# A hybrid attention/convolution layer on eight cores: w_down in tiles, scores ahead of products, projection groups in halves, row loads behind weights

### What is the reference?

```
mod = silu(c) @ W_ada + b_ada            # six vectors: shift, scale, gate, twice
h   = RMSNorm(x) * (1 + scale1) + shift1
p   = h @ W_in                           # q, k, v (8 heads of 64), forget logits, x_in, B, C
A   = forgetting attention: softmax(q.k/8 + F[t] - F[s]), causal; q, k RMS-normed per head
B   = B * causal_dwconv3(C * x_in)
x   = x + gate1 * (concat(A, B) @ W_out)
h2  = RMSNorm(x) * (1 + scale2) + shift2
u   = causal_dwconv3(h2 @ W_up)          # 2 x 2816 channels
x   = x + gate2 * ((silu(u_gate) * u_val) @ W_down)
```

### What does the change do?

Six edits:

1. w_down comes as 22 tiles, one or two behind each of the first 19 panels that are fetched at `si`; unit `wdn` goes.
2. In each attention step `s` of item n + 2 stands ahead of `p` of item n.
3. Each projection group and each half of an output tile is cut in two units of four matmuls, `("h", u)` and `u`, with half the weight each; `cv` becomes `cx`, `cc`, `cb`, and `o` becomes `oa` and `o`. So attention units can stand between the halves.
4. VectorE copies a q/k bank as soon as it is written, and ScalarE squares the copy.
5. SyncE waits ahead of each of the loads of row tiles 2 to 7 for a weight to land.
6. PSUM banks, waits and counts follow the new units.

```diff
@@ attention_units
     for n, i in enumerate(mine):
-        out.append((("p", i), 0.45))
         if n + 2 < len(mine):
             out.append((("s", mine[n + 2]), 0.45))
+        out.append((("p", i), 0.45))
...
+def group(u):
+
+    return [("h", u), u]
...
     for j in range(4):
-        main.append([("cv", tc, j)] + ([("fin", tc, prev)] if prev is not None else []))
+        main.append(group(("cx", tc, j)) + ([("fin", tc, prev)] if prev is not None else [])
+                    + group(("cc", tc, j)) + group(("cb", tc, j)))
...
-    weight = {"v": 1.7, "fg": 1.7, "qk": 1.7, "fin": 0.2, "cv": 5.2}
     out = []
     for n, us in enumerate(main):
-        out += [(u, weight[u[0]]) for u in us]
+        out += [(u, 0.2 if u[0] == "fin" else 0.85) for u in us]
...
+    def out_tile(t):
+        return [(u, 0.85) for u in group(("oa", t)) + group(("o", t))]
+
+    outs += out_tile(0) + out_tile(1)
     for t in range(12):
         if t < 8:
             outs.append((("na", 16 + t), 0.0))
         if t + 2 < 12:
-            outs.append((("o", t + 2), 3.4))
+            outs += out_tile(t + 2)
...
-            if idx == 6:
-                seq.append(("wdn",))
@@ TensorE
+                elif u[0] == "h":
+                    projection(u[1], range(0, 4))
+                elif u[0] in ("v", "fg", "qk", "cx", "cc", "cb"):
+                    projection(u, range(4, 8)).then_inc(s["pe_" + u[0]], 1)
+                elif u[0] in ("oa", "o"):
+                    projection(u, range(4, 8)).then_inc(s["pe_o"], 1)
...
                     if u[0] == "ya" and g == 0:
                         if hf == 0:
-                            pe.wait_ge(s["d_wdn"], 16)
+                            pe.wait_ge(s["d_wdn"], 16 * NJ)
@@ ScalarE
                 elif u[0] == "qk":
                     k = N[u]
-                    act.wait_ge(s["pe_qk"], k)
+                    act.wait_ge(s["v_qc"], k)
                     if k > 2:
                         act.wait_ge(s["pe_ss"], k - 2)
                         act.wait_ge(s["a_sq"], k - 2)
-                    act.activation(out=SQ[k % 2], in_=bank(BANK[u]), func=AF.Square).then_inc(s["a_sq"], 1)
+                    act.activation(out=SQ[k % 2], in_=QC[k % 2], func=AF.Square).then_inc(s["a_sq"], 1)
@@ VectorE
                 elif u[0] == "qk":
                     k = N[u]
-                    dve.wait_ge(s["a_sq"], k)
+                    dve.wait_ge(s["pe_qk"], k)
                     if k > 2:
                         sem, val = fin_read(k - 2)
                         dve.wait_ge(s[sem], val)
@@ GpSimd
-                elif u[0] == "wdn":
-                    pool.wait_ge(s["pe_a"], len(ITEMS))
-                    pool.wait_ge(s["pe_s"], len(ITEMS))
-                    pool.dma_start(out=WDN, in_=Dm["w_down"]).then_inc(s["d_wdn"], 16)
...
                     if idx + 3 < 2 * NJ:
                         pool.wait_ge(s["pe_u"], 2 * idx + 2)
                         up_panel(idx + 3)
+                    if idx == 0:
+
+                        pool.wait_ge(s["pe_a"], len(ITEMS))
+                        pool.wait_ge(s["pe_s"], len(ITEMS))
+                    if idx < NJ - 3:
+                        for j in range(idx * NJ // (NJ - 3), (idx + 1) * NJ // (NJ - 3)):
+                            pool.dma_start(out=WDN[:, j, :], in_=Dm["w_down"][:, j, :]).then_inc(s["d_wdn"], 16)
@@ SyncE
                     t = u[1]
                     sp.wait_ge(s["v_xn"], t + 1)
                     sp.wait_ge(s["a_ssq"], t + 1)
+                    if t < 6:
+
+                        sp.wait_ge(s[("d_ada6", "d_ada7", "d_wk", "d_wc0", "d_wc2", "d_wc3")[t]], 16)
                     sp.dma_start(out=X[t % 2], in_=Dm["x"][rows(t + 2), :]).then_inc(s["d_x%d" % (t % 2)], 16)
```

More of the change, by code:

```diff
@@ L427, in freed, with projection @@
                     pe.wait_ge(s[sem], val)
+            def projection(u, part):
+                first = part[0] == 0
+                tc = u[1] // 4 if u[0] in ("v", "oa", "o") else u[1]
+                if first:
+                    if u[0] == "v":
+                        if u[1] == 0:
+                            pe.wait_ge(s["d_wv"], 16)
+                        pe.wait_ge(s["v_ev"], n_ev(u[1]))
+                        if u[1] in (1, 2, 3):
+                            pe.wait_ge(s["a_ev"], 8 * ((u[1] + 1) // 2))
+                    elif u[0] == "qk" and tc == 0 and u[2] == 4:
+                        pe.wait_ge(s["d_wk"], 16)
+                    elif u[0] == "qk" and tc == 0 and u[2] == 0:
+                        pe.wait_ge(s["d_wq"], 16)
+                    elif u[0] == "cx" and tc == 0:
+                        pe.wait_ge(s["d_wc%d" % u[2]], 16)
+                    elif u[0] in ("oa", "o"):
+                        pe.wait_ge(s["p_fold"], 8)
+                        pe.wait_ge(s["v_norm"], 8 * (tc + 1))
+                        pe.wait_ge(s["p_cv"], 4 * (tc + 1))
+                    freed(u)
+                for kc in part:
+                    if u[0] == "v":
+                        lhs, rhs = HT[tc % 2][:, kc, (u[1] % 4) * 128:(u[1] % 4 + 1) * 128], WV[:, kc, 0:512]
+                    elif u[0] == "fg":
+                        lhs, rhs = WV[:, kc, 512:640], HT[tc % 2][:, kc, :]
+                    elif u[0] == "qk":
+                        n = u[2] % 4
+                        lhs, rhs = (WQ if u[2] < 4 else WK)[:, kc, n * 128:(n + 1) * 128], HT[tc % 2][:, kc, :]
+                    elif u[0] in ("cx", "cc", "cb"):
+                        n = ("cx", "cc", "cb").index(u[0])
+                        lhs, rhs = WC[u[2]][:, kc, n * 128:(n + 1) * 128], HT[tc % 2][:, kc, :]
+                    else:
+                        nh, cols = (0 if u[0] == "oa" else 1), slice((u[1] % 4) * 128, (u[1] % 4 + 1) * 128)
+                        lhs = ATT[tc][:, kc, cols] if kc < 4 else CONV[tc][:, kc - 4, cols]
+                        rhs = WOUTG[kc][:, nh * 512:(nh + 1) * 512]
+                    ins = pe.matmul(bank(BANK[u]), lhs, rhs, start=kc == 0, stop=kc == 7)
+                return ins
             for u in SEQ:
@@ L543, in tensor_program @@
                     ins.then_inc(s["pe_a"], 1)
-                elif u[0] == "o":
-                    t = u[1]
-                    tc, t4 = divmod(t, 4)
-                    cols = slice(t4 * 128, (t4 + 1) * 128)
-                    pe.wait_ge(s["p_fold"], 8)
-                    pe.wait_ge(s["v_norm"], 8 * (tc + 1))
-                    pe.wait_ge(s["p_cv"], 4 * (tc + 1))
-                    for nh in range(2):
-                        freed((u, nh))
-                        for kc in range(8):
-                            lhs = ATT[tc][:, kc, cols] if kc < 4 else CONV[tc][:, kc - 4, cols]
-                            ins = pe.matmul(bank(BANK[u, nh]), lhs, WOUTG[kc][:, nh * 512:(nh + 1) * 512],
-                                            start=kc == 0, stop=kc == 7)
-                        ins.then_inc(s["pe_o"], 1)
                 elif u[0] == "u":
```

75 lines of the change are left out of this document (36 added, 39 removed).

### What does the profiler show before the change?

How to read it: one execution, slowest core, us unless ns; L and a number is a source line. 1 busy time by engine, 2 the same in 40 slices (tenths; PEclk the granted TensorE clock), 3 DMA queues, 4 the chain that set the end, 5 groups by cost and what they waited for, 6 DMA issues and landing times.

```text
span 1090.5 us, 15036 instructions; the slowest of 8 cores (1075.8 to 1090.5 us)
## 1 busy us (share of the span) xinstructions
PE 887.3 (81%) x4426; PEld 401.5 (37%) x4512; DVE 575.8 (53%) x886; ACT 464.1 (43%) x686; POOL 203.2 (19%) x268
## 2 busy tenths in 40 slices
PE   1397877677768886868889933999999999989998
PEld 1243333233333332333334411444444444434443
DVE  4568435544354424333426840778584677767432
ACT  2345345466557665657543420444420444434100
POOL 3041142024104540001001120222000122322000
PEclk9999889799999999999999976999999999999999
DMA  9993322233101110423635587344252434433142
GB/s 186 202 187 92 69 59 58 59 72 55 22 18 50 47 51 13 146 104 93 169 99 179 109 144 126 63 76 76 61 213 93 96 59 78 77 59 59 32 145 94
DMA packets 26415, 100.59 MB, mean 92 GB/s; under 512 B 2912, under 2 KB 4192, under 8 KB 25696
## 3 DMA queue, kind: packets, MB, share of 16 engines
q0 software_dynamic: 11072, 47.98, 26.3%
q1 hardware_dynamic: 15264, 51.64, 14.0%
HBM read 129.75 MB, written 16.78 MB: 134 GB/s over the span
## 4 chain that ended last, share of the span: by engine, by line
PE 58%; DMA 14%; ACT 9%; issue 9%; DVE 7%; POOL 3%; ACTq 1%; DVEq 0%; POOLq 0%; SPq 0%
PE ps L572 21%; PE ps L589 13%; DMA arena<-w_up 9%; PE ps L493 5%; PE ps L555 4%; ACT arena L674 4%; DMA arena<-w_v 4%; PE ps L541 4%; PE ps L479 3%; PE ps L525 3%; PE ps L461 3%; DVE arena L770 2%; ACT arena L703 1%; DVE arena L807 1%; POOL arena L983 1%
## 5 line engine op out<-in xcount | busy, mean ns | idle before, releaser
L572 PE MATMUL ps<-arena 128*128 128x512 bf16 x1379 | 309.9, 382 | 44.5 <-DMA arena<-w_up 42.6
L572 PEld LDWEIGHTS ps<-arena 128*128 128x128 bf16 x1408 | 137.3, 98 | 215.3 <-issue 56.6
L674 ACT ACTIVATE arena<-ps 128x1024 bf16<-128x1024 f32 (+2 forms) x160 | 138.6, 894 | 92.1 <-PE ps L525 74.8
L894 DVE SCALAR_TENSOR_TENSOR arena<-ps,arena 128x1023 f32<-128x1023 f32 x88 | 112.5, 1279 | 112.6 <-ACT arena L703 72.4
L703 ACT ACTIVATE arena<-ps,arena 128x1024 f32<-128x1024 f32 x88 | 97.5, 1111 | 131.5 <-PE ps L572 73.7
L589 PE MATMUL ps<-arena 128*128 128x512 bf16 x689 | 152.5, 379 | 0.8
L541 PE MATMUL ps<-arena 128*128 128x512 bf16 (+3 forms) x314 | 85.5, 352 | 51.0 <-ACT arena L674 28.3
L897 DVE SCALAR_TENSOR_TENSOR arena<-ps,arena 128x1022 f32<-128x1022 f32 x88 | 112.7, 1281 | 10.2 <-DVE arena L894 1.4
L589 PEld LDWEIGHTS ps<-arena 128*128 128x128 bf16 x704 | 68.5, 98 | 81.3
L493 PE MATMUL ps<-arena 128*128 128x512 bf16 x373 | 89.1, 392 | 8.3 <-DVE arena L770 3.8
L525 PE MATMUL ps<-arena 128*128 128x512 bf16 (+3 forms) x312 | 84.2, 351 | 6.0 <-DVE arena L774 4.0
(11 more groups left out here) (91 smaller groups left out, 826.6 us busy)
## 6 DMA issues: line engine op xcount, KB each, us to landing
arena<-w_up POOLq DMA_DIRECT2D x44, 512.0 KB, 5.5
arena<-x SPq DMA_DIRECT2D x32, 512.0 KB, 4.5
arena<-w_ada POOLq DMA_DIRECT2D x24, 512.0 KB, 7.4
arena<-x1d SPq DMA_DIRECT2D x24, 512.0 KB, 4.2
x1d<-arena SPq DMA_DIRECT2D x16, 512.0 KB, 3.5
out<-arena SPq DMA_DIRECT2D x16, 512.0 KB, 3.0
arena<-w_down POOLq DMA_DIRECT2D x1, 5632.0 KB, 39.0
arena<-w_out SPq DMA_DIRECT2D x8, 512.0 KB, 3.6
```

Of the source, the lines that this page charges most:

```text
L572: ins = pe.matmul(P[:, t2 * 512:(t2 + 1) * 512], UPAN[idx % 3][:, kc, gv * 128:(gv + 1) * 128], H2T[kc][:, hf * 1024 + t2 * 512:hf * 1024 ...
L674: act.activation(out=PT[i % 3][:, 0:width], in_=bank(BANK[u], 2)[:, 0:width], func=AF.Exp).then_inc(s["a_p"], 1)
L894: dve.scalar_tensor_tensor(out=ac[:, 1:1024], in0=P[:, 0:1023], scalar=pk["fcw"][:, 3 * cc + 1:3 * cc + 2], in1=ac[:, 1:1024], op0=ALU.mul ...
```

### How long did it take before?

| | |
|---|---|
| time, median of 3 runs | 1093.06 us (1089.74 to 1094.71) |
| the profiled execution | 1092.12 us; span of its slowest core (6) 1090.5 us |
| spans of the eight cores | 1075.8 to 1090.5 us |
| granted TensorE clock, mean | 0.954 to 0.960 |
| busy, share of the span | TensorE 81%, VectorE 53%, ScalarE 43%, GpSimd 19% |

### Did it help?

Change in run time: -3.0%.

The changed kernel took 1059.31 us in the median of 4 runs (1056.68 to 1061.75), the kernel before 1091.97 us beside it. The ratio is 0.970, 95% interval 0.967 to 0.973. The forecast was 1050 us, with a range of 1029 to 1078. The total is where it was expected, but by luck: two of its four terms were far off and cancelled each other.

What follows compares the result with a forecast made beforehand. TensorE was taken to bound the kernel where it is fed, with idle time at the start, in attention and at 628 us. The sum was 1092.1 - 36 + 19 - 25 + 0 = 1050 us, range 1029 to 1078.

Steps and rivals of the forecast that it cites:

- the hole at 628 us: Before the up-projection, TensorE waits 33.5 us for a w_up panel queued behind the single w_down transfer.
- the attention's waits: Probabilities-times-values products wait 28.3 us for ScalarE's exp and 22.3 us for GpSimd's mask, 50.6 us in all.
- the start: The first projection matmul starts at 49.8 us, when w_v has come.
- Part 1: w_down in 22 tiles behind w_up panels: the wait and its lowered clock go, gain 36 us, from 0 to 36.
- Rival C: In the up-projection each transfer pays its landing by itself, TensorE loses 29 us of the gain: 1079 us; chance 0.05.
- Part 2: Row tiles 2 to 7 sent later: tile 4 delays the evictions and first projection to 69.2 us, 19 us lost.
- Rival A: At the start the later rows cost nothing, because tile 4 comes in time: 1031 us; chance 0.07.
- Part 3: In attention, scores ahead and groups in halves: gain 25 us, half of 50.6 us of waits; range 8 to 42.
- Rival B: The new attention order brings nothing, idle time moves to the scores or evictions: 1075 us; chance 0.15.
- Part 4: q/k copied, then squared: earlier bank release and the square's new wait taken as even, 0 us, from -8 to +12.
- 2.8 each where TensorE needs about 2: First group of rows: round of copy, square, sum, activations and products takes 5.6 us for every second k group.
- Rival D: The square behind the copy delays ScalarE's exps, product waits don't shrink, TensorE stalls at 32 q/k groups: 1116 us; chance 0.05.

Runs made afterwards that it cites:

- the kernel with the order altered: The changed kernel with ScalarE's square before VectorE's copy, row-tile waits kept, evictions of tiles 0 to 3 ahead of tile 4's normalization; ratio 0.925 to the kernel before.
- both undone: The changed kernel without the late row tiles and without the copy ahead of the square; ratio 0.913 to the kernel before.
- Whole groups with the scores first: As both undone, but projection groups and output tiles in one piece again, scores still ahead; ratio 0.939 to the kernel before.
- half groups with the product first: As both undone, but the product again ahead of the scores, groups still cut in halves; ratio 0.933 to the kernel before.

### Why was the prediction right in its total, and where it failed?

**What bounds the kernel** was read rightly: the hole at 628 us, the attention's waits, the start.

**Part 1, -36.** Measured -35.2 in its section and -34.5 alone. The tiles are covered as worked out. Rival C, the landings that don't overlap, is out: 20 panels and the 22 tiles were issued and landed in a stretch in which TensorE idled for 0.6 us of 168. The Trainium skill ("DMA: Bandwidth & Descriptors", Anatomy of one DMA) gives each transfer a fixed 2.0 us beside its bytes. The 18 panels and 20 tiles issued from 606.6 us on had all landed by 735.6 at the latest (the last panel's issue at 722.0 us and the longest landing of one, 13.6; the last tile's at 720.7 and 13.9), within 129 us; by that page's figures, one after the other, they would be an estimated 143 us (18 x 4.4 + 20 x 3.2). So the fixed part does not add in full from one transfer to the next; no run here shows how much of it does.

**Part 2, +19.** Measured +19.9 at the first projection and 17 us in the whole kernel. Each step on the path that the prediction followed held: w_k's landing, the landing of tile 4 beside w_c, the order on ScalarE and VectorE. Rival A is out, and the kernel with the order altered shows the mechanism. It shows too what the prediction left out: tile 3 is late as well, so that without tile 4 in front the start would still have been 12.6 us late.

**Part 3, -25.** The failed step is the factor of one half: it was 58.5 us, the difference between before and both undone in the attention section. I had taken the waits of L541 as the upper end and half of them as the value, "since the other idle time has other causes, some of which will show up in the freed time". Hardly any did: idle time fell by 46 us, nearly the whole 50.6, so the upper end was the right value for it; and busy time fell by 12 on top, which the bound had no place for. Rival B, that the idle time moves elsewhere, is out.

**Part 4, 0.** The failed step is "2.8 each where TensorE needs about 2", and with it the range of -8 to +12. The cost is 40 to 43.5 us, 18 to 19 in the first group of rows and 23 to 27 in the attention. The round was laid out rightly and then divided by two, for the two buffers. But on ScalarE the square of group k stands ahead of the root of group k - 1. Once the square waits for the copy, the copy for the product of group k - 2, the root of k - 1 and its product are late too. So in the first group of rows the round of some 6 us is paid for each group, not for every second. Rival D named this mechanism, but tied it to a missing gain of part 3 and gave it 1116 us; the waits are there (80.1 us of ScalarE), while the gain came as well. A second thing had no place in the term or in that rival: some 18 to 20 us of the cost are busy time of TensorE at a lower granted clock, the rest its idle time.

So 36, 19, 25 and 0 made 1050. What the sections and the single edits show is -35, +20, -58.5 and +43 with 5 us less in the last section, which differs by up to 10 us between kernels that are alike there: 1092 - 35 + 20 - 58.5 + 43 - 5 = 1056.5, near the 1059.3 measured. The errors of +43 and -33.5 nearly cancelled, and both terms lie outside the ranges that the prediction gave them (-8 to +12, and 8 to 42); that the total came out was luck. What is open: why TensorE's busy time in the attention fell by 12 us from before to both undone, for the same matmuls. Busy time times granted clock is an estimate of what it would be at full clock: 347.8 x 0.93 = 323 before and 335.5 x 0.94 = 315 with both undone, so some 4 of the 12 us are the clock and 8 are not. Whole groups with the scores first (343.8 x 0.94) and half groups with the product first (333.3 x 0.97) give 323 too; only halves and scores ahead together have the 8 us.

### What carries over to other kernels?

Before an operation is moved behind another engine's result, write out what stands behind it on its own in-order engine: two buffers allow two rounds at once only if neither's second step queues behind the other's first. A load may be put behind a more urgent one only after following the loaded tile through every engine's order to what it stands ahead of. When several edits are costed at once, each term deserves a range and a test of its own, since a good total can be two mistakes; here the two parts that paid gave 8.7% and the whole change 3.0%. And where waits are spread between matmuls, look at the granted clock of the stretch beside its idle time: the waits are not the whole price.

### What did the runs show of the hardware?

A row tile of 512 KB that lands in 3.4 us at best took 11.8 us beside the queue of casting weight transfers, near the 11.1 of the earlier trace rows: the price of a late load is that of the traffic it falls into. The wait of TensorE for a transfer, 33.5 us, came with a granted clock of 0.66 in that stretch; with the hole gone it was 1.00 over the whole 168 us. And short waits between matmuls came with a lower clock too: with the square behind the copy the stretch to the first scores had 0.89 and 0.86, with the square first 0.99 and 1.00, and the same matmuls were busy 56.5 and 57.2 us in place of 50.6 and 51.3.
